# Attention on TensorE: projection units placed by a search, and the merge's first gate product moved into the last group's slots

### Which function is being tuned?

```python
for l in range(2):
    u, uc = modulated rms_norm of h (512 latent tokens) and hc (256 context tokens)
    ya = diff_attention(...)      # 4 groups of 2 score maps, width 128
    yb = mla(...)                 # 8 heads, 64 + 32 rotated
    yw = window_gqa(...)          # 8 query heads, 2 key heads, window 128
    h  = h + mod * merge_branches(u, (ya, yb, yw), w_branch, w_gate, b_gate, w_o)
    ...                           # the feed-forward part; layer 0 does the context rows too
def merge_branches(u, ys, w_branch, w_gate, b_gate, w_o):
    gates = sigmoid(u @ w_gate + b_gate)          # 3 branches x 1024
    proj = einsum('bsnc,ncd->bsnd', stack(ys), w_branch)
    return sum(gates * proj, axis=-2) @ w_o
```

### What was edited?

- Units of projection pieces go to slots by a dynamic program over a cost of slot loads and of hand-overs between pieces, instead of in equal shares. Query and key projections are cut into 8 and 4 units instead of 4 and 2.
- The context columns of the queries (q1) go behind the keys, and may lie in the first slots of the group that uses them; only the context blocks wait for them.
- The first of the merge's four gate products is made in the slots of the last group, in the pieces' bank, and copied raw to SBUF; its sigmoid comes later. In the merge, gate product p+1 stands ahead of branch product p. The weight order follows.
- The window attention's values are projected with the features on the partitions and turned by six transposes after the first query projection, where they were projected token by token; the first query projection no longer waits for the rotated keys.

```diff
+def place(units, want):
+    ...
+                if x % 3 == 2:
+                    full, item = full + (item - want[x // 3] * avg) ** 2 / 40, 0
+    ...
+                if u == 0 and last is not None:
+                    gap = x - last[0]
+                    more += BUSY[last[1]][last[0] % 3][gap] if gap < 2 else 0
+    ...
     def units_at(self, i, slot):
         g, q = self.items[i]
-        if g == 3:
-            return g, []
-        return g + 1, self.slots(g + 1).get(3 * q + slot, [])
+        return g + 1, (self.gate_slots() if g == 3 else self.slots(g + 1)).get(3 * q + slot, [])
+    def gate_slots(self):
+        if 4 not in self.placed:
+            units = [((p, u, 8 if r == 0 else 4), 7, "act", 3 * self.nq) for p, (i, r) in enumerate(self.gate_parts())
+                     for u in range(8 if r == 0 else 4)]
+            self.placed[4] = place(units, [1] * (3 * self.nq - 1) + [3])
+        return self.placed[4]
...
+def gate_piece_pe(k, A, p, u, of):
+    ...
+    if u == 0:
+        if p:
+            pe.wait_ge("gate_raw", (tag, p - 1))
+        else:
+            A.read_pe(k, A, 3, A.count(A, 3) - 1)
+    ins = project_part(k, k.B[1][:, 0:region[1]], A.gate, KC, 128 * i, k.U, region, u, of)
+    ...
+def gate_piece_act(k, A, p):
+    ...
+    if p == 0:
+        turn_act(k)
+        a.wait_ge("mm", (tag, "s", A.last(2), 1))
+    a.wait_ge("mm", (tag, "gate", p))
+    a.e.activation(A.sg[i][:, c0:c0 + n], k.B[1][:, 0:n], ACT.Copy).then_inc(*a.inc("gate_raw", (tag, p)))
...
-    return ["q0", "k0", "rq", "rk"] + (["q1"] if A.ctx_out else []) + ["k1"] + (["v0", "v1", "v2"] if g % 2 == 0 else [])
+    return ["q0", "k0", "rq", "rk", "k1"] + (["q1"] if A.ctx_out else []) + (["v0", "v1", "v2"] if g % 2 == 0 else [])
...
-    return (4, 14) if w[1] == "0" else (2, 14)
+    return (8, 7) if w[1] == "0" else (4, 7)
...
-    token_major(k, lambda i: B[4 + i], tile, 128, 128, k.U, KC,
-                lambda i: pe.inc("mm", ((tag, "v"), i), *([("tile", tile.j)] if i else [])))
+    for r, region in enumerate(BOTH):
+        project(k, B[4 + r][:, 0:region[1]], tile, KC, 128, k.U, region).then_inc(
+            *pe.inc("mm", ((tag, "vT"), r), *([("tile", tile.j)] if r else [])))
...
 def merge_pe(k, M):
     pe, A, l, n = k.pe, M.A, M.l, M.n
+    merge_gate_pe(k, M, 1)
+    pe.wait_ge("attended", A.tag)
+    pe.wait_ge("gate_raw", (A.tag, len(A.gate_parts()) - 1))
+    if M.finish:
+        diff_norm_pe(k, A)
     for p in range(4):
-        tile = view(take(k, (l, "gate", n, p)), KC)
-        for i in range(2):
-            ...
+        if 1 <= p < 3:
+            merge_gate_pe(k, M, p + 1)
         tile = view(take(k, (l, "br", n, p)), 4)
...
 def merge_act(k, M):
             if p:
+                a.wait_ge("mm", ("gate", l, n, p, i))
                 if not M.A.first:
                     a.wait_ge("branch_add", (l, n, p - 1, i))
                 else:
                     a.wait_ge("branch", (l, n, p - 1, i))
+            else:
+                a.wait_ge("gate_raw", (M.A.tag, len(M.A.gate_parts()) - 1))
```

More of the change, by code:

```diff
@@ L2765, in rope_pool @@
     g.e.tensor_tensor(x[0:m, 0:TX], x[0:m, 0:TX], a.C[0:m, :], ALU.mult).then_inc(*g.inc("rope_cos", key))
[L2768 to L2775, removed]
 def key_parts(kind, q):
@@ L2786 @@
 NSMALL = 64
+BUSY = {"act": ((40, 25), (15, 3), (13, 0)), "dve": ((30, 10), (20, 2), (40, 15))}
+def place(units, want):
+    avg = sum(c for _, c, _, _ in units) / sum(want)
+    best = {(0, None, 0): (0, ())}
+    for x in range(3 * len(want)):
+        step = {}
+        for (done, end, part), (cost, path) in best.items():
+            n, load, more, last = done, 0, 0, end
+            while True:
+                full, item = cost + more + load * load / 80, part + load
+                if x % 3 == 2:
+                    full, item = full + (item - want[x // 3] * avg) ** 2 / 40, 0
+                at = (n, last, item)
+                if at not in step or full < step[at][0]:
+                    step[at] = (full, path + (n - done,))
+                if n == len(units):
+                    break
+                (p, u, of), c, reader, limit = units[n]
+                if x >= limit:
+                    break
+                if u == 0 and last is not None:
+                    gap = x - last[0]
+                    more += BUSY[last[1]][last[0] % 3][gap] if gap < 2 else 0
+                load += c
+                n += 1
+                last = (x, reader) if u == of - 1 else None
+        best = step
+    cost, path = min(v for (done, _, _), v in best.items() if done == len(units))
+    out, done = {}, 0
+    for x, n in enumerate(path):
+        out[x] = [units[done + i][0] for i in range(n)]
+        done += n
+    return out
 class Attention:
@@ L2801, in __init__ @@
         self.p_at = None
+        self.placed = {}
     def plan(self, k):
@@ L2842, in units_at, with gate_parts @@
         g, q = self.items[i]
-        if g == 3:
-            return g, []
-        return g + 1, self.slots(g + 1).get(3 * q + slot, [])
-    def slots(self, g):
[L2850 to L2870, removed]
+        return g + 1, (self.gate_slots() if g == 3 else self.slots(g + 1)).get(3 * q + slot, [])
+    def gate_parts(self):
+        return [(i, r) for i in range(2) for r in range(len(self.qreg))]
+    def gate_slots(self):
[4 more added lines that the diff above has]
+        return self.placed[4]
+    def slots(self, g):
+        if g not in self.placed:
+            slots, units = 3 * (self.nq - 1), []
+            for p in range(self.count(self, g)):
+                n, c = self.units(self, g, p)
+                w = self.name(self, g, p)
+                units += [((p, u, n), c, "dve" if w[0] == "r" else "act", slots + 3 if w[0] == "v" or w == "q1" else slots)
+                          for u in range(n)]
+            self.placed[g] = place(units, [1] * (self.nq if units[-1][3] > slots else self.nq - 1))
+        return self.placed[g]
     def pieces_at(self, i, slot):
@@ L2896, in attention_pool @@
             g, ps = A.pieces_at(i, slot)
-            for p in ps:
+            for p in ps if g < 4 else ():
                 A.piece_pool(k, A, g, p)
@@ L2932, in slot_pe @@
     for p, u, of in units:
-        A.piece_pe(k, A, g, p, u, of)
+        if g == 4:
+            gate_piece_pe(k, A, p, u, of)
+        else:
+            A.piece_pe(k, A, g, p, u, of)
+def gate_piece_pe(k, A, p, u, of):
+    pe, tag = k.pe, A.tag
+    (i, r), last = A.gate_parts()[p], len(A.gate_parts()) - 1
+    region = A.qreg[r]
+    if p == 0 and u == 0:
+        A.gate = view(take(k, (A.l, "gate", A.n, 0)), KC)
+    if u == 0:
[4 more added lines that the diff above has]
+    ins = project_part(k, k.B[1][:, 0:region[1]], A.gate, KC, 128 * i, k.U, region, u, of)
+    if u == of - 1:
+        ins.then_inc(*pe.inc("mm", (tag, "gate", p), *([("tile", A.gate.j)] if p == last else [])))
+def gate_piece_act(k, A, p):
+    a, tag = k.act, A.tag
+    i, r = A.gate_parts()[p]
+    c0, n = A.qreg[r]
+    if p == 0:
[3 more added lines that the diff above has]
+    a.e.activation(A.sg[i][:, c0:c0 + n], k.B[1][:, 0:n], ACT.Copy).then_inc(*a.inc("gate_raw", (tag, p)))
 def bank_free_pe(k, A, g, p):
@@ L2950, in scores_pe @@
     H.ready_pe()
+    if q >= 4:
+        H.context_pe()
     if i == 0:
@@ L3108, in slot_act @@
     for p in ps:
-        A.piece_act(k, A, g, p)
+        if g == 4:
+            gate_piece_act(k, A, p)
+        else:
+            A.piece_act(k, A, g, p)
 def attention_act(k, A):
@@ L3135, in slot_dve @@
     for p in ps:
-        A.piece_dve(k, A, g, p)
+        if g < 4:
+            A.piece_dve(k, A, g, p)
+        elif p == 0:
+            turn_dve(k)
 def attention_dve(k, A):
@@ L3167, in diff_plan @@
     A.plan(k)
+    A.sg = [m.sb("sg", [128, T]) for _ in range(2)]
+    A.name = lambda A, g, p: diff_pieces(A, g)[p]
     A.count, A.units, A.read_pe = diff_count, diff_units, diff_read_pe
@@ L3177, in ready_pe @@
         def ready_pe(g=g):
-            k.pe.wait_ge("loaded", (tag, "q", g))
+            k.pe.wait_ge("loaded", (tag, "q0", g))
             k.pe.wait_ge("loaded", (tag, "k", g))
@@ L3181, in ready_pe @@
             k.pe.wait_ge("roped", (tag, "k", g))
[L3182 removed]
+        H.ready_pe, H.context_pe = ready_pe, lambda g=g: k.pe.wait_ge("loaded", (tag, "q", g))
 def diff_pieces(A, g):
[L3187 removed]
+    return ["q0", "k0", "rq", "rk", "k1"] + (["q1"] if A.ctx_out else []) + (["v0", "v1", "v2"] if g % 2 == 0 else [])
 def diff_count(A, g):
@@ L3240, in diff_piece_pe @@
         if u == of - 1:
-            ins.then_inc(*pe.inc("mm", (tag, w, g), *([("tile", A.tile.j)] if w == "k1" else [])))
+            ins.then_inc(*pe.inc("mm", (tag, w, g), *([("tile", A.tile.j)] if w == ("q1" if A.ctx_out else "k1") else [])))
 def diff_piece_act(k, A, g, p):
@@ L3322, in diff_norm_plan @@
     A.gd = k.m.sb("gd", [128, 1])
```

(88 more changed lines are left out.)

5 lines of the change are left out of this document (removed).

### What does the profiler show before the change?

The page is one execution under the profiler, slowest core; times in us unless marked ns, Lnnn a source line. Parts: engine busy times, 40 slices in busy tenths (PEclk is TensorE's granted clock), DMA queues, the critical chain, the costliest instruction groups (busy, mean ns, idle before and its releaser), DMA issues.

```text
span 5220.0 us, 67116 instructions
## 1 busy us (share of the span) xinstructions
PE 4890.2 (94%) x27321; PEld 4127.0 (79%) x27321; DVE 3112.8 (60%) x5380; ACT 1926.7 (37%) x2848; POOL 1264.5 (24%) x1009
## 2 busy tenths in 40 slices
PE   7998989998799999999899898999999899889999
PEld 7887878788689999997677786788888577667787
DVE  4544455779757999986433535356666444454545
ACT  3445522234833333333432415223223443342332
POOL 1111000036745666652210012100000210020000
PEclk8998999999999999999999999999999999999999
DMA  4111114422568999983001010123322111113222
GB/s 159 49 53 58 41 56 154 161 86 86 213 233 316 344 346 347 346 313 139 26 29 62 17 63 17 57 81 121 109 110 99 41 50 53 45 38 105 81 97 73
DMA packets 157154, 636.29 MB, mean 122 GB/s; under 512 B 12352, under 2 KB 62544, under 8 KB 106288
## 3 DMA queue, kind: packets, MB, share of 16 engines
q1 hardware_dynamic: 112528, 467.97, 24.7%
q0 software_dynamic: 42240, 160.88, 8.3%
q10 hardware_dynamic: 2080, 3.15, 0.2%
HBM read 595.25 MB, written 36.70 MB: 121 GB/s over the span
## 4 chain that ended last, share of the span: by engine, by line
PE 81%; DVE 9%; ACT 5%; DMA 2%; issue 2%; POOL 1%; DVEq 0%; ACTq 0%; SPq 0%; POOLq 0%
PE banks L269 68%; PE banks L2966 2%; PE banks L2971 1%; PE banks L3065 1%; DVE cols L2997 1%; ACT P L3015 1%; PE banks L3092 1%; PE banks L1022 1%; DVE oa L2275 1%; DMA X<-ctxT_in 1%; PE banks L395 1%; PE banks L954 1%; PE banks L348 1%; PE banks L1013 1%; ACT high L203 1%
## 5 line engine op out<-in xcount | busy, mean ns | idle before, releaser
L218 DVE TENSOR_TENSOR low<-raw,high 128x2048 fp32r<-128x2048 f32 (+2 forms) x333 | 736.7, 2213 | 697.9 <-ACT high L203 674.0
L269 PE MATMUL banks<-UH,high 128*128 128x512 f32 (+2 forms) x2784 | 1017.3, 365 | 45.4 <-DVE UL L510 11.8
L269 PE MATMUL banks<-UL,high 128*128 128x512 f32 (+2 forms) x2784 | 1003.1, 360 | 0.0
L269 PE MATMUL banks<-UH,low 128*128 128x512 f32 (+2 forms) x2784 | 1002.7, 360 | 0.0
L203 ACT ACTIVATE high<-raw 128x2048 fp32r<-128x2048 f32 (+3 forms) x341 | 619.9, 1818 | 656.7 <-PE banks L269 294.3
L269 PEld LDWEIGHTS banks<-UH,high 128*128 128x128 f32 (+1 forms) x2784 | 526.0, 189 | 146.0 <-issue 41.2
L269 PEld LDWEIGHTS banks<-UH,low 128*128 128x128 f32 (+1 forms) x2784 | 526.8, 189 | 87.2
L269 PEld LDWEIGHTS banks<-UL,high 128*128 128x128 f32 (+1 forms) x2784 | 526.3, 189 | 82.9 <-issue 0.7
L269 PE MATMUL banks<-UpH,high 128*128 128x384 f32 (+1 forms) x1152 | 396.5, 344 | 5.8 <-POOL low L231 4.9
L269 PE MATMUL banks<-UpH,low 128*128 128x384 f32 (+1 forms) x1152 | 395.4, 343 | 0.0
L269 PE MATMUL banks<-UpL,high 128*128 128x384 f32 (+1 forms) x1152 | 395.3, 343 | 0.0
(11 more groups left out here) (423 smaller groups left out, 9868.7 us busy)
## 6 DMA issues: line engine op xcount, KB each, us to landing
raw<-uT_in SPq DMA_DIRECT2D x64, 1024.0 KB
raw<-ev_in SPq DMA_DIRECT2D x64, 1024.0 KB
raw<-up_in SPq DMA_DIRECT2D x44, 1024.0 KB
raw<-ada_in SPq DMA_DIRECT2D x40, 1024.0 KB
gd<-stage SPq DMA_DIRECT2D x12, 2048.0 KB, 6.8
gt<-gd SPq DMA_DIRECT2D x32, 768.0 KB, 12.9
side<-ada_in SPq DMA_DIRECT2D x24, 1024.0 KB, 10.0
raw<-gate_in SPq DMA_DIRECT2D x24, 1024.0 KB
```

The lines of the kernel that those rows point to most:

```text
L218: v.e.tensor_tensor(k.low[j % RAW][:, 0:w], k.raw[j % RAW][:, 0:w], k.high[i % SPL][:, 0:w].bitcast(F32), ALU.subtract).then_inc(*v.inc("w ...
L269: ins = pe.e.matmul(out, x, y, start=start and i == 0 and j == 0, stop=stop and i == n - 1 and j == 2)
```

### How long did it take before?

| what | value |
|---|---|
| median of 3 runs | 5225.89 us (5223.86 to 5232.66) |
| profiled execution, its own time | 5221.33 us |
| its span | 5220.0 us |
| TensorE busy | 4890.2 us (94%) |
| TensorE weight load busy | 4127.0 us (79%) |
| VectorE busy | 3112.8 us (60%) |
| ScalarE busy | 1926.7 us (37%) |
| GpSimd busy | 1264.5 us (24%) |
| chain that ended last, by engine | TensorE 81%, VectorE 9%, ScalarE 5%, DMA 2% |

### Faster or slower?

Faster: a run takes 1.5% less time than it did.

The changed kernel takes 5147.56 us (median of 4 runs, 5143.93 to 5153.46) against 5226.96 us for the kernel before, run beside it: 79.4 us less, a ratio of 0.985 with a 95% interval of 0.9836 to 0.9863. The profiled execution has a span of 5142.6 us, 77.4 us less than before.

A forecast was written before the change was run, and what follows sets the result against it. TensorE was taken to bound the two attention layers; 28 us (gate product in slots) plus 16 (order of pieces) minus 4 (merges) gave 40 us; forecast 5184 us, 8 times in 10 between 5140 and 5218.

The forecast's parts named there:

- the gate product: First gate product moved into the last group's slots of both layers' attentions: 28 us won, against 4 us cost in the merges.
- the order of pieces: Projection pieces in both layers: the new order takes half the hand-over waits, 6 us in the second layer, 10 in the first.
- the change adds no product: Both attention layers: the change only moves the first gate product, work that has to be done anyway, into last-group slots.
- three waits in a row: End of the second layer's window attention: scores wait 1.86, 1.64 and 1.56 us for exponentials, with nothing to interleave.
- 1.2 us for each last-group block, 30 blocks: Last groups: four blocks in each of three second-layer attentions, six in the first, about 1.2 us won each, 36 us.
- the discount from 36 to 28 us: Last groups: waits on the exponentials vanish only where a slot stands just ahead, so 28 of 36 us is won.
- the 4 us of cost: All six merges: gate product p+1 waits for its bank, freed by multiply and sigmoid, mostly hidden beside the branch product.
- The strongest way to slower: Merges: VectorE or ScalarE weight splits delay each new gate product 4 to 5 us, twelve times; about 5240 us; slower 0.10.

### Why was the prediction right, and why its sum was half of what was measured?

**The cause of the outcome.** The 79.4 us are three separate gains, and each was measured by undoing it alone in the changed kernel: 33.3 us for the first gate product in the last group's slots together with the step ahead in the merge, 26.5 us for the placement of the projection units, and 19.5 us for the new start of the window attention. Their sum is 79.3 us. That it meets 79.4 so closely is luck, since the changed kernel's own runs spread from 5143.93 to 5153.46 us and its median stands in all three differences; but no interaction of much more than 5 us can hide between the parts.

**Direction, bound and range held.** TensorE sets the time there and its waits are what the change can take away; the forecast was faster, 5184 us in a range of 5140 to 5218, and 5147.56 us was measured. That the range held is in part luck: its lower end was 7.6 us away, and the sum was 40 us against 79.4 (it would give 5186 us; 5184 was forecast). Half of what it lacked, 19.5 us, is a term missing altogether; the rest is two terms sized too small, the gate product (24 us with its cost, 33.3 measured) and the order of pieces (16 us, 26.5 measured).

**The missing term: "the change adds no product."** The step that failed is the one that took the products as given, and so put the new start of the window attention at nothing. Its values were 144 matmuls of 128 columns and became 24 of 512 and 24 of 256, with six transposes. A matmul of 128 columns came every 0.112 us, one of 256 columns every 0.12 us and one of 512 every 0.23 us, so the same arithmetic in narrow matmuls took 16.2 us where the wide ones take 8.6 and the transposes 0.8. The first query projection also no longer waits 2.43 us for the rotated keys, nor runs its next eight matmuls at half the clock. The start of the window attention became 11.8 us shorter in each layer in the two traces; with the old start put back the kernel took 5167.06 us, 19.5 more. The diff showed it, and the sum had nothing for it.

**The gate product in empty slots: forecast 28 us, 24 with the cost in the merge; measured 33.3 for both together.** The mechanism was right: with all gate products in the merge the scores wait 33.2 us for the exponentials, 14.3 with one of them in the slots. (Of the three waits in a row that the forecast took for scores, 1.86, 1.64 and 1.56 us, the third is that of the transposes for a copy; such waits fell as well, from 13.5 to 5.3 us with those of the products with the values.) But "1.2 us for each last-group block, 30 blocks" spread the gain evenly, and it isn't even: from its first scores to the end of its merge the latent attention gains 0.2 and 0.5 us, the diff attention 14.0 and 8.9, the window attention 8.9 and 5.9. The latent scores take 2.75 us per block and leave TensorE no wait to fill between blocks. Where scores take 1.14 to 1.35 us (window) a block gave 1.5 us, and in the diff attention, whose scores take 1.56 us, 2.2 to 2.3. Over all 30 blocks that is 1.1 us each by the times and 1.3 by the traces, so 1.2 was near it by luck; what made the term too small are the discount from 36 to 28 us, for waits without a slot ahead, and the 4 us of cost.

**The order of pieces: forecast 16 us, measured 26.5.** Mis-sized, and at other places than thought. I took half of the waits between pieces, 6 us in the second layer and 10 in the first. With the old placement put back alone, the first layer is about 29 us longer (by attention 18.2, 8.5 and 2.1) and the second no different on balance: 4.6 us longer in the latent attention, 3.5 and 2.3 shorter in the other two. The waits between pieces did halve in the first layer, from 30.8 us in the kernel before to 14.9, but rose in the second, from 22.9 to 26.2. Those 15.9 us are little more than half of the 29 us; the rest was not traced. With the search kept but the context queries and the values tied to the old deadline the kernel took 5160.95 us, 13.4 more than with the licence to come late; so the licence, that only layer 0's context blocks use for the queries, is about half of it. In the window attention of layer 1 groups 1 to 3 became 6.9 us longer, and one wait stands out; ScalarE and TensorE in the timeline of the changed kernel:

```profile
4570.95 1.90 ACT L203 ACTIVATE high<-raw 128x2048 fp32r<-128x2048 f32 x1
4572.75 0.58 ACT L3221 ACTIVATE q<-banks 128x512 f32<-128x512 f32 x1
...
4573.38 2.08 PE L3739 MATMUL banks<-q,r 128*128 128x512 f32 x2 [2.65 <-ACT q L3221]
```

A weight split of 1.90 us stands on ScalarE ahead of the copy of q, TensorE waits 2.65 us for it, and the granted clock falls behind the wait. Over groups 1 to 3 of that attention it was 1.00 before and is 0.93 after, an estimated loss of up to 5 us (0.07 of 74.5):

```profile
4611.00:4678.70 67.70, 60.22 (x456) 42.79 (x456) 48.04 (x137) 40.32 (x100) 22.92 (x14) 1.00 0.07 24
```

```profile
4531.40:4605.90 74.50, 65.01 (x454) 44.41 (x455) 50.66 (x137) 41.37 (x100) 22.89 (x14) 0.93 0.07 22
```

The placement alone isn't to blame: with the old one put back the stretch still takes 72.2 us, with a wait of 3.66 us of the scores at this place and the same clock of 0.93. Which part of the change brings the other 4.6 us is open.

**The step ahead in the merge: forecast a cost of 4 us, in truth the condition of the gain.** In the changed kernel the wait for the sigmoid that frees the bank was 1.1 us in all six merges together. With the first gate product in the slots but the merge without the step ahead the kernel took 5196.04 us, worse by 15 us than with all gate products in the merge. The strongest way to slower was looked for at the right engines (weight splits ahead of the next step on VectorE and ScalarE), and the chain is there, but the second gate product, which the step ahead puts there, covers it. Without it TensorE waits 6.80 to 7.41 us in each of the four merges without a normalisation and 5.32 and 4.89 us in the two with one; the bare chain begins with a copy of 0.38 us, a table load of 1.28 us and two sigmoids of 1.76 us together. The Trainium skill, page "ScalarE: Activation LUTs", section "What ACT_TABLE_LOAD costs", gives about 1283 ns for the load; the trace agrees with 1.28 us.

### What carries over to other kernels?

Read the diff for products that change shape, not only for work that moves: here a matmul of 128 columns cost nearly as much as one of 256 (0.112 and 0.12 us), and turning the result afterwards cost 0.82 us. Work put into empty slots is free only where the timeline shows a wait on the engine itself, so count the waits stage by stage rather than per block. If the moved work used to cover a chain on other engines, something must take its place there, or the move costs more than it brings.

### What did the runs show of the hardware?

The narrow matmuls of the window's values were bound by something other than their columns: half the columns took nearly the same time. Weight loads in that product of the kernel before, start and duration:

```profile
4580.38 0.19 PEld L269 LDWEIGHTS banks<-high,UH 128*128 128x128 f32 x1
4580.49 0.19 PEld L269 LDWEIGHTS banks<-low,UH 128*128 128x128 f32 x1
```

A weight load starts every 0.11 us, and so does a matmul, at a granted clock of 1.00; each load lasts 0.19 us in the rows, so they overlap. That the loads set the pace fits this, but no run changed them alone. The Trainium skill, page "TensorE: Matmul & The Clock Gate", section "LDWEIGHTS (loading the stationary operand)", says that a load takes its number of columns divided by 1.2, in ns, some 107 ns for 128; the spacing of 112 ns agrees with that, the 0.19 us of a row do not. The section "Back-to-back issue gap" of that page gives about 81 ns per matmul of 128 columns and 131 ns for one of 512 in a sustained stream; here it was 112 and 233 ns, and the measurement decides.

A wait costs more than its length when the clock falls behind it. With the first gate product in the slots but without the step ahead in the merge, around the chain of copy, sigmoids and splits that nothing covers at the end of layer 0's window attention (stretch, length, busy us and count of TensorE, weight loads, VectorE, ScalarE, GpSimd, then TensorE's granted clock, DMA share and GB/s):

```profile
3252.00:3256.00 4.00, 0.00 (x0) 0.00 (x0) 1.84 (x3) 2.00 (x3) 0.00 (x0) 0.55 0.00 0
3256.00:3260.00 4.00, 3.04 (x7) 1.86 (x8) 3.93 (x6) 0.00 (x0) 0.00 (x0) 0.50 0.00 0
3260.00:3264.00 4.00, 4.00 (x17) 3.09 (x18) 1.17 (x2) 0.00 (x0) 0.00 (x0) 0.67 0.00 0
```

TensorE had been idle for 7.41 us; the granted clock was 0.50, the lower level of 1.2 GHz, and matmuls of 512 columns came every 0.43 us instead of 0.23. I had not counted on that: it adds to the price of the bare chain. Over the whole of the kernels before and after it cancels, since their mean granted clocks are both 0.973; but it moves between stages: at the window's start it cost the kernel before some 1.6 us behind a wait of 2.4 us, and in groups 1 to 3 of layer 1's window attention it is the kernel after that runs at 0.93.
